# A twentieth ring place for the expert weights, in the buffer of accumulated sums

**Profiler page.** The page is one execution under the profiler, slowest core; times in us unless marked ns, Lnnn a source line. Parts: engine busy times, 40 slices in busy tenths (PEclk is TensorE's granted clock), DMA queues, the critical chain, the costliest instruction groups (busy, mean ns, idle before and its releaser), DMA issues.

```text
span 1023.1 us, 22739 instructions
## 1 busy us (share of the span) xinstructions
PE 1004.9 (98%) x10130; PEld 572.1 (56%) x10130; DVE 268.2 (26%) x420; ACT 246.2 (24%) x424; POOL 53.9 (5%) x158
## 2 busy tenths in 40 slices
PE   8999999999999899999999999999999999999995
PEld 7987888888898744533334444444444444444331
DVE  7677455554857610000000000000000000000022
ACT  7667434353866200001000000000000000000121
POOL 5000000000101000000000001001000100100110
PEclk9999999999999999999999999999999999999998
DMA  8577665653447999999999999999999999999994
GB/s 288 187 257 256 200 203 170 200 182 105 159 162 291 391 406 419 418 417 410 419 408 415 419 419 406 419 419 408 418 419 419 396 418 419 391 396 419 418 418 176
DMA packets 124910, 346.87 MB, mean 339 GB/s; under 512 B 7224, under 2 KB 42080, under 8 KB 124816
## 3 DMA queue, kind: packets, MB, share of 16 engines
q1 hardware_dynamic: 119632, 331.64, 83.0%
q0 software_dynamic: 4448, 13.02, 3.6%
q10 hardware_dynamic: 736, 0.80, 0.2%
HBM read 340.71 MB, written 4.72 MB: 338 GB/s over the span
## 4 chain that ended last, share of the span: by engine, by line
PE 91%; DMA 3%; DVE 2%; ACT 1%; SPq 1%; issue 1%; DVEq 0%; ACTq 0%
PE ps L2061 28%; PE ps L2124 14%; PE ps L2072 11%; PE ps L1593 8%; PE ps L1595 8%; PE ps L1594 8%; PE ps L2129 6%; DMA raw_gu<-in_w_in 2%; DMA ring<-in_moe_w_down 2%; PE ps L2082 1%; SPq L885 1%; PE ps L2158 1%; PE ps L1600 1%; PE ps L1981 0%; PE ps L1767 0%
## 5 line engine op out<-in xcount | busy, mean ns | idle before, releaser
L2061 PE MATMUL ps<-ring,xg 128*32 128x512 f32 (+2 forms) x2736 | 315.1, 551 | 0.6 <-ACT xg L1506 0.6
L2124 PE MATMUL ps<-ring,moe_ht 128*32 128x512 f32 x1184 | 149.4, 593 | 1.3 <-DMA ring<-in_moe_w_down 1.1
L2072 PE MATMUL ps<-ring,xg 128*32 128x256 f32 (+2 forms) x2064 | 147.1, 357 | 0.0
L2072 PEld LDWEIGHTS ps<-ring,xg 128*32 128x32 f32 x2064 | 67.1, 110 | 131.3 <-issue 128.6
L2061 PEld LDWEIGHTS ps<-ring,xg 128*32 128x32 f32 x2736 | 86.2, 110 | 77.2 <-issue 44.1
L1593 PE MATMUL ps<-hi_gu,xt_hi 128*128 128x512 f32 (+1 forms) x336 | 126.2, 376 | 1.6 <-DVE lo_gu L2316 1.1
L1595 PE MATMUL ps<-hi_gu,xt_lo 128*128 128x512 f32 (+1 forms) x336 | 123.0, 366 | 0.0
L1594 PE MATMUL ps<-lo_gu,xt_hi 128*128 128x512 f32 (+1 forms) x336 | 122.9, 366 | 0.0
L1488 ACT ACTIVATE moe_silu<-ps 128x512 f32<-128x512 f32 (+2 forms) x24 | 13.4, 557 | 332.4 <-PE ps L2072 274.2
L2771 DVE TENSOR_TENSOR moe_hidden<-moe_silu,ps 128x512 f32<-128x512 f32 (+2 forms) x24 | 15.3, 638 | 244.2 <-PE ps L2072 142.9
L1593 PEld LDWEIGHTS ps<-hi_gu,xt_hi 128*128 128x128 f32 x336 | 63.7, 190 | 13.2 <-issue 1.1
(11 more groups left out here) (347 smaller groups left out, 1009.0 us busy)
## 6 DMA issues: line engine op xcount, KB each, us to landing
ring<-in_moe_w_down SPq DMA_DIRECT2D x74, 1024.0 KB, 16.7
ring<-in_moe_w_up SPq DMA_DIRECT2D x59, 1024.0 KB, 17.7
ring<-in_moe_w_gate SPq DMA_DIRECT2D x57, 1024.0 KB, 16.4
ring<-in_moe_w_gate SPq DMA_DIRECT2D x27, 768.0 KB, 16.9
ring<-in_moe_w_up SPq DMA_DIRECT2D x24, 768.0 KB, 14.5
raw_gu<-in_dense_w_gate SPq DMA_DIRECT2D x22, 512.0 KB, 4.0
raw_gu<-in_dense_w_up SPq DMA_DIRECT2D x22, 512.0 KB, 4.9
raw_d<-in_dense_w_down SPq DMA_DIRECT2D x11, 1024.0 KB, 4.8
```

Of the source, the lines that this page charges most:

```text
L2061: last = pe.matmul(ps[tile(q), (B_GATE, B_UP)[part], 0:w // 2], xg[:, rows_at, k, tile(g)], weights[:, h * w // 2:(h + 1) * w // 2], start ...
L2072: last = pe.matmul(out, xg[:, rows_at, k, A_SLOTS:SLOTS], own, start=k == 0, stop=k == KT - 1)
L2124: last = pe.matmul(ps[tile(q), B_YA, :], moe_ht[:, at:at + 32], weights[:, h * 512:(h + 1) * 512], start=start, stop=stop)
```

**Timings so far.**

| | before |
|---|---|
| median of 3 runs | 1027.08 us |
| the profiled execution | 1026.35 us, span 1023.1 us |
| granted TensorE clock, mean | 0.995 |
| TensorE (PE) busy | 1004.9 us (98%) |
| transfers | 346.87 MB, mean 339 GB/s |
| the chain that ended last, by engine | PE 91%, DMA 3%, DVE 2%, ACT 1%, SPq 1%, issue 1% |
| GB/s in slices 13 to 20 of 40 (25.6 us each) | 291 391 406 419 418 417 410 419 |
| GB/s in slices 33 to 40 | 418 419 391 396 419 418 418 176 |

**Reference program.**

```python
D_MODEL, SEQ, D_FF, N_EXPERTS, TOP_K = 1024, 256, 2816, 8, 2

def swiglu(t, w_gate, w_up, w_down):
    return (jax.nn.silu(t @ w_gate) * (t @ w_up)) @ w_down

def moe_swiglu(h, w_router, w_gate, w_up, w_down):
    ...
    top_vals, top_idx = lax.top_k(logits, TOP_K)
    top_w = jax.nn.softmax(top_vals, axis=-1)
    gates = jnp.sum(jax.nn.one_hot(top_idx, N_EXPERTS, dtype=jnp.float32) * top_w[..., None], axis=1)
    out = jnp.zeros((B * S, Dm), dtype=jnp.float32)
    for e in range(N_EXPERTS):
        ye = swiglu(t, w_gate[e], w_up[e], w_down[e]).astype(jnp.float32)
        out = out + gates[:, e:e + 1] * ye
```

**Modification.** A 20th place, S_ACC, lies in `acc`. Its first piece (the 20th of all) waits for `slot_gate_mm`, the signal of the last matmul that reads `onehots`. The two places in `xt_slots` and the new one are now handed out up to the last w_down piece of the seventh expert, in place of the two up to the sixth expert's end; the pieces behind that use 17 places, as the last two experts' did before.

```diff
-XT_EXPERTS = 6
...
-S_XT_HI, S_XT_LO, S_ROWS = RING, RING + 1, RING + 2
+S_XT_HI, S_XT_LO, S_ROWS, S_ACC = RING, RING + 1, RING + 2, RING + 3
...
-    turn = RING_ORDER + [S_XT_HI, S_XT_LO, S_ROWS]
+    turn = RING_ORDER + [S_XT_HI, S_XT_LO, S_ROWS, S_ACC]
+    before_gathers = PIECE[E - 2, CHUNKS - 1, DOWN, 2]
     for p, c, part, i in PIECE:
         slot = turn.pop(0)
-        while p >= XT_EXPERTS and slot in (S_XT_HI, S_XT_LO):
+        while len(SLOT) > before_gathers and slot in (S_XT_HI, S_XT_LO, S_ACC):
             slot = turn.pop(0)
...
+            if slot == S_ACC:
+                return acc[:].rearrange("p t d -> p (t d)")
...
-            [sem(f"ring_loaded{n}") for n in range(6, RING)] + x0_loaded + [x1_loaded]
+            [sem(f"ring_loaded{n}") for n in range(6, RING)] + x0_loaded + [x1_loaded, ffn_rows_loaded]
...
+                elif SLOT[n] == S_ACC:
+                    sp.wait_ge(slot_gate_mm, 1)
                 elif SLOT[n] != S_ROWS:
                     sp.wait_ge(first_used, FIRST_PIECES)
```

**After the run.** Change in run time: +0.91%.

The changed kernel takes 1038.3 us (median of 8 runs, 1036.41 to 1041.16) against 1028.13 us for the kernel before, measured beside it; the ratio is 1.0091, 95% interval 1.007 to 1.0113, so the change costs 0.7 to 1.1%. On the 1027.1 us that the prediction started from, that ratio is about 1036.4 us.

The account below looks back on a forecast made before the run. The prediction took TensorE as busy without a gap and the transfers as just in time, so any delay of their end delays the kernel. 10 us lost less about 3 us gave about +6.5 on 1027.1: 1033.5 us, between 1026.0 and 1038.0.

Parts of the forecast that it names:

- The transfers are the bound behind the busy TensorE, and the end has no slack.: Expert phase, 345 to 1002 us: transfers near 417 GB/s are just in time; hastening their end gives back only 1.1 us.
- Ten microseconds of transfers lost.: SyncE issues nothing from 355.20 to 380.05 us; the queue lies dry from near 371 to 381 or 382 us.
- About 3 us come back, since the dip in the transfers at 870 to 921 us vanishes.: Places serving through the seventh expert should fill the dip, which loses about 3 us of transfer time against 419 GB/s.
- The second expert's pieces still land 6 us ahead of need.: After the dry queue, TensorE does not feel the loss at once: the second expert's pieces were estimated 6 us early.
- The predicted +6.5 us: Whole kernel: 10 us lost, less about 3 us of vanished dips, no slack behind: about +6.5 us on 1027.1.
- Within 1%: Whole kernel's time changes by no more than 1% either way; chance 0.76.
- The rival that SyncE's standing costs by itself: In SyncE's queue, each microsecond it stands is lost: about 1034 to 1036 us with the place from the 24th piece.

**Why the prediction was nearly right, and which term was off.**

The main cause is the new wait in SyncE's queue. The twentieth piece waits for the last read of the one-hots; SyncE issues in order, so it issued nothing from 355 to 379.5 us, the pieces in flight were used up by about 370 us, and the transfers lay dry until about 381 us. Shown: that wait added alone to the kernel before, without any new place, gave 1038.27 us, a ratio of 1.0101 (1.008 to 1.0121), against 1.0091 (1.007 to 1.0113) for the whole change; and all the places of the change with the wait out of the way, by handing the new one out first at the 29th piece, gave 1027.11 us, 0.9987 (0.997 to 1.0004).

Point by point:

- *The transfers are the bound behind the busy TensorE, and the end has no slack.* Right. The hole is at 370 us and the first long waits come at 980 us; from there on the matmuls of the last expert start at the pace of the pieces, 2.49 us for 1 MB. Why the bill comes so late can be read from the steps of TensorE: an expert of 96 tokens takes it 2.58 us for a piece of 1 MB (two halves of 1.29), a little more than the 2.5 us of the transfers, and one of 64 tokens, as the second and the last, 1.72 us. So, behind the hole, the lead of the transfers shrinks only in those two. A hole of less than half the size, made by handing the place out at the 22nd piece, cost 5.7 us (3.5 to 7.8) for 5.1 us of missing transfers.

- *Ten microseconds of transfers lost.* Right in kind, a little small: 4.80 MB were missing, 11.5 us at 417 GB/s. The times for it came from the trace of before: the last piece ahead of the stop lands some 15 us after its issue (15.8 us measured), and the wait ends with the matmul that reads the one-hots (379.47 us, then the issue at 379.49).

- *About 3 us come back, since the dip in the transfers at 870 to 921 us vanishes.* This is the step that failed: nothing came back. From 345 to 400 us the changed kernel moved 17.86 MB, the kernel before 22.69 (11.6 us at 417 GB/s); from 400 to 1000 us it moved 248.05 MB, the kernel before 248.15. The dip did get shallower, from 393 to 408 GB/s over 870 to 920 us, 15 x 50 / 417 = 1.8 us. But as much was lost elsewhere: 980 to 1000 us fell from 419 to 399 GB/s, 1.0 us, and 500 to 550 us from 412 to 403, 1.1 us (with the wait alone that stretch ran at 413 GB/s, so this is not the wait's doing; its cause is open). Nor were more places needed to fill the dip: with the wait alone and the places as before, 870 to 920 us ran at 406 GB/s. With the two places serving longer and nothing else changed, the stretch gained 1.3 us of transfers, its middle (885 to 900 us) still ran at 375 GB/s (379 before), and the time stayed as it was, ratio 0.9999 (0.9983 to 1.0014). In that middle, in the kernel before, GpSimd's queue moved 0.66 MB, from stores of expert results and a gather issued from 881.7 to 886.0 us; whether these make the dip was not isolated.

- *The second expert's pieces still land 6 us ahead of need.* The 6 us were not measured. TensorE waited for no piece in the second expert, but right behind it, at 534.78 us, 0.48 us for a piece of the third: the lead was used up there once.

- *The predicted +6.5 us* was thus 10 less some 3, where the traces show 11.6 less nothing. By the ratio the change costs 9.4 us (7.2 to 11.6), 1036.4 us on the 1027.1 us of the forecast and near the upper end of its range of 1026 to 1038; the median itself, 1038.3 us, lies just outside, but was taken where the kernel before took 1028.13 us. The two profiled executions lie 1038.16 - 1026.35 = 11.8 us apart, partly because that of before was 1.8 us quicker than its median. Within 1% was the likeliest outcome named, and the ratio of 1.0091 is within it, though the interval reaches over it.

The rival that SyncE's standing costs by itself also fell: with the place handed out at the 24th piece SyncE stood for 10.7 us, from 368.3 to 379.0 us, with pieces in flight all the while, and the ratio was 0.9998 (0.9978 to 1.0018).

The Trainium skill, in "Perfetto Trace Analysis", section "DMA Instruction — HWDGE (DVE, Sync)", says that such a transfer's semaphore wait is held by the issuing sequencer, not by the DMA engines, and that an issue's span in the profile leaves out the movement of the data. This trace agrees: the issue row of the nineteenth piece spans 0.37 us, its data land 15.8 us after, and the DMA engines emptied while the sequencer waited.

What stays open is why the longer service of the two places gives nothing although it hastens transfers before 920 us. The last expert uses 17 places in every version. TensorE's waits for weights after 400 us were 3.5 us with the new place handed out from the 29th piece and 3.1 us with the longer service alone, against 1.1 us before. But those two executions also began the experts earlier (353.42 and 354.73 us against 355.74), and their last wait for weights ended only 0.5 and 1.6 us later (1002.59 and 1003.63 us against 1002.08). So a part of these waits can be TensorE being early; with one profiled execution of each kernel the rest stays unexplained.

**What to carry to other kernels.**

A new buffer in a ring is only as good as the time at which it is first free: in a queue that issues in order, its first wait holds back every piece behind it. Reckon the transfers lost as the length of the stop, less the time that the pieces in flight still take (here about 15 us), plus the restart (here about 2 us). By this estimate stops of 24.5, 22.7 and 18.1 us lose 11.5, 9.7 and 5.1 us; 11.5, 9.9 and 5.1 us were missing. Where it is positive, a kernel that ends at the pace of its transfers pays it at its end (9.4, 10.4 and 5.7 us, each give or take 2), however much earlier it was; here, giving the place out four turns later made it nothing. Before a dip in the rate is counted as a gain, ask whether it would fill anyway: with the transfers some 10 us behind, this one mostly did, without any new place.

**What the runs showed of the hardware that was not expected.**

TensorE's clock fell after waits of 1.21 and 2.91 us that lay 1.9 us apart. Stretches of the changed kernel (the last three columns are granted clock, DMA share, GB/s):

```profile
980.00:984.00 4.00, 1.92 (x16) 0.42 (x16) 0.00 (x0) 0.00 (x0) 0.00 (x0) 1.00 1.02 413
984.00:986.00 2.00, 0.71 (x4) 0.20 (x8) 0.00 (x0) 0.00 (x0) 0.00 (x0) 0.65 1.01 413
986.00:988.00 2.00, 2.00 (x16) 0.39 (x8) 0.00 (x0) 0.00 (x0) 0.00 (x0) 0.50 1.02 415
988.00:990.00 2.00, 1.66 (x20) 0.42 (x16) 0.04 (x1) 1.22 (x2) 0.00 (x0) 1.00 0.96 344
```

From 986 to 988 us the granted clock was 0.50, its 1.2 GHz level, and the matmuls of one piece took 3.23 us in place of 1.92; from 988 us it was 1.00 again. That 1.3 us hardly counted, since TensorE waited 0.34 us for the next piece all the same.

The transfers also came back quickly from an empty queue: after the issue at 379.49 us the rate was 82 GB/s in the step from 380.25 us, 180 in the next and 404 from 381.75 us, so a restart cost some 2 us. And this one core kept up 419 GB/s over whole slices of 25 to 26 us with pieces of 1 MB and 768 KB queued behind each other. The Trainium skill, in "DMA: Bandwidth & Descriptors", section "Where 436 GB/s comes from", puts the ceiling of the fabric at 435 GB/s and one core's share of the memory's rate at about 358 GB/s; its section "Bandwidth" ties the second figure to both cores of a pair streaming. The 419 GB/s of this one core lie above the second and under the first: here, where one core runs the kernel, the share did not bind.
